# Column pairs of an MLP: first block, products of weight sums, second block, with ScalarE seeding the second block's accumulators

## The chip, the cores and the metric

The kernel runs on one core of a Trainium2 chip. The metric is the device time of one execution in microseconds. Engines are named as in the profile: PE is TensorE, DVE is VectorE, ACT is ScalarE, POOL is GpSimd, SP is SyncE, which issues most DMAs.

## The reference

Two layers of a decoder trunk on 256 tokens with 2048 channels, in f32. Each layer has three parallel token mixers (sparse attention, a convolution module, attention into 256 memory tokens), gates that merge them, an output projection, and an MLP. The change touches the MLP alone:

```python
D_MODEL = 2048
SEQ = 256
DEPTH = 2
FFN_DIM = 4 * D_MODEL
...
        h2 = rms_norm(x, norm2_g[l])
        x = x + jnp.square(jax.nn.relu(h2 @ w_up[l])) @ w_down[l]
```

## The kernel before

**Splits.** Every f32 operand of a product is split into a high part and a low part of type fp32r (`hi` and `lo` for weights, `hT_hi`/`hT_lo` and `bT_hi`/`bT_lo` for tokens), and a product is three matmuls: high by high, high by low, low by high. Weights arrive from DRAM in chunks of 1 MB (512 rows of the weight, 512 columns) in one of four slots of `raw`. A **unit** is half a chunk: two row tiles of 128. For each unit ACT copies the high part (`hi<-raw`), DVE subtracts it (`lo<-raw,hi`), and PE multiplies. `hi` and `lo` hold four units, so the parts of a unit can't be made before PE is done with the unit four earlier (semaphore `unit_done`). SP asks for a chunk when DVE has made the low parts of the slot's last user (`lo_ready`).

**MLP.** The 8192 hidden channels are worked off in four quarters of 2048 per layer (`qu`). A quarter has four steps `j`, each a pair of column blocks of 512: j = 0 and 1 multiply by w_up (up pairs; their result is squared behind a Relu, transposed and split into `bT_hi`, `bT_lo`), j = 2 and 3 multiply by w_down (down pairs; their result is scaled by `squared_rstd` and added to `x_tok`). The last quarter of layer 0 has its w_down half in the plain way, so there are 14 + 16 = 30 pairs.

**A pair** has two column blocks of eight units each, and saves matmuls on its first two units (`SEVEN` = 2) by Winograd's seven products of 2 x 2 blocks: the blocks are two halves of the tokens, two row tiles of a unit, and two column blocks. It needs four sums of tokens (`token_sums`, in the step before) and four sums of weights (`w_sum`, DVE; `w_sum_hi`, ACT; `w_sum_lo`, DVE), which the four products of weight sums read. Units 0 and 1 of the first column block have 6 matmuls, those of the second block 3, all others 12; the four products of weight sums have 6 each.

**PSUM** has eight banks of 512 columns. `acc[:, 1]` holds the first block's two token halves, `acc[:, 0]` the second's; `sc` and `tp` have two banks each. The products p1, p6, p7 and p5 of a pair stay in `sc` and `tp` banks. DVE puts the four sums of them into `u_sum` and adds those to the accumulators' results in the next pair (`rest_of_up_pair`, `rest_of_pair`).

**Order.** It is written out by hand: each engine has a program of its own that runs over the 16 units `i` of a pair, and tables of numbers say behind which unit a step stands on its engine. `PAIR_CHUNKS` gives the chunk order, in which the second block's first chunk stands third. The products of weight sums come behind the twelfth unit (`W_USED_AT` = 11). The sums of weights are made behind the low parts of units 6 to 9 (`W_SUMS_AT`). `HID_FILL` gives the units behind which PE transposes the squared hidden rows of the up pair before, four transposes for each of four quarters of them (k = 0 and 1 for the first block, 2 and 3 for the second); ACT and DVE take each group four units later into `bT_hi` and `bT_lo`. PE waits for these (`hidden_here`) ahead of units 0, 4 and 6 of the first block in step j = 2. Units are counted in the order in which PE works them off; those of the first block keep their number in the new order.

Of the kernel before, what the change touches and what calls it, by code (L numbers as in the profile page):

```python
# [202 lines left out]
PAIR_UNITS = [(b, 2 * c + i) for b, c in PAIR_CHUNKS for i in range(2)]  # L203
SEVEN = 2

# [6 lines left out]
W_SUMS_AT = [6, 7, 8, 9]  # L212
W_SPLIT_AT = [10, 11, 11, 11]
W_USED_AT = 11
R11_AT, U_AT = 13, [14, 15]
TOKEN_SUMS_AT, NORM_SUMS_AT = 6, 17
HID_FILL = [0, 1, 3, 4]
HID_SLOT = [0, 2, 3, 1]
HID_SQUARED_AT = [1, 4]


class Place:
# [53 lines left out]
def build(nc, x, mem, positions, norm1_g, w_in, q_norm_g, k_norm_g, mem_norm_g, w_mem_kv, mq_norm_g,  # L276
# [3 lines left out]
    with ctx:  # L280
# [67 lines left out]
        tokens = at("tokens", [P, 4, SEQ], S + 54 * kb)  # L348
        s_sum = at("s_sum", [P, 4, SEVEN, P], S + 58 * kb)
# [150 lines left out]
        first_copied = sem("first_copied")  # L500
        seven_free = sem("seven_free")
# [69 lines left out]
        def _(sp):  # L571
# [9 lines left out]
            def load_pair(pair, source, c0):  # L581
# [70 lines left out]
        def _(pe):  # L652
# [222 lines left out]
            def product(o, a_hi, a_lo, w_hi, w_lo, first, last):  # L875

                pe.matmul(o, a_hi, w_hi, start=first, stop=False)  # L877
                pe.matmul(o, a_hi, w_lo, start=False, stop=False)  # L878
                return pe.matmul(o, a_lo, w_hi, start=False, stop=last)  # L879

            def hidden_fill(i, qu, j):

                if i in HID_FILL:
                    k = HID_FILL.index(i)
                    if k % 2 == 0:
                        pe.wait_ge(hid_squared, here.next("hid"))
                    fill(("hid", qu, j, k), [u_sum[:, HID_SLOT[k], n * P:(n + 1) * P] for n in range(4)])

            def seven_products(l, qu, j):
# [5 lines left out]
                p1, p5, p6, p7 = sc_seen[:, 0], tp_seen[:, 0], tp_seen[:, 1], sc_seen[:, 1]  # L895
                rows0, rows1 = slice(0, P), slice(P, SEQ)
                for i, (b, u) in enumerate(PAIR_UNITS):
                    if i == 0:
                        pe.wait_ge(acc_free[1], here.next("acc1"))
                        if pair > 0:  # L900
                            pe.wait_ge(seven_free, pair)
# [1230 lines left out]
```

## Time and profile before

| | us |
|---|---|
| median of 3 runs | 2829.26 |
| lowest, highest | 2828.16, 2829.79 |
| profiled execution: span from first to last instruction | 2827.0 |
| PE busy in it | 2817.1 |
| DVE, ACT busy | 2063.3, 1558.7 |
| third pair (j = 2 of the first quarter) | 44.03 |
| fourth pair (j = 3) | 42.16 |

The profiled execution is one run of the program with the profiler on; its own time is not listed apart from its span, and the runs' median is 2.3 us above that span. A line of a timeline is an instruction with its start and duration, and in brackets how long its engine had been idle and what released it. Matmuls overlap: their durations add up to more than the time between their starts.

### The profile page before, as it was taken

Reading aid. Unit: us, or ns where it says so; the run is one execution under the profiler, and the core shown is the slowest. Engines: PE = TensorE matmul, PEld = TensorE weight load, DVE = VectorE, ACT = ScalarE, POOL = GpSimd, SP = SyncE. Lnnn points to the kernel's source line nnn. Section 1 sums busy time; section 2 is a strip of 40 time slices with the busy share of each in tenths; the row PEclk is TensorE's granted clock in tenths of the full one; section 3 lists DMA queues with packets and bytes.
Section 4 is the critical chain, followed back from the end, with each engine's and each line's share of the span. In section 5 each row is a group of like instructions: output and inputs, shape, how many; then the busy total and the mean of one; then the engine's idle time right before and its main releaser. Section 6 shows DMA issues by size and latency. Waiting matters only on the chain.

```text
span 2827.0 us, 32980 instructions
## 1 busy us (share of the span) xinstructions
PE 2817.1 (100%) x12924; PEld 2332.6 (83%) x12924; DVE 2063.3 (73%) x2247; ACT 1558.7 (55%) x2048; POOL 185.4 (7%) x205
## 2 busy tenths in 40 slices
PE   9999999999999999999999999999999999999999
PEld 7888888888888888888888888888888888888887
DVE  6688656556788888887656976555667887887887
ACT  6777644444554655555448776444455555455463
POOL 1124100000000000000002251000000000000000
PEclk9999999999999999999999999999999999999999
DMA  8655566755565565666566555667555655655645
GB/s 304 210 170 176 167 194 208 238 190 198 178 208 172 202 218 167 210 220 208 180 218 210 169 179 166 194 206 238 194 194 166 220 192 181 215 167 208 214 164 179
DMA packets 274795, 557.76 MB, mean 197 GB/s; under 512 B 13232, under 2 KB 13232, under 8 KB 272464
## 3 DMA queue, kind: packets, MB, share of 16 engines
q1 hardware_dynamic: 268896, 526.68, 55.3%
q0 software_dynamic: 5744, 28.97, 3.5%
q8 instruction: 102, 1.67, 0.2%
q14 instruction: 53, 0.43, 0.0%
HBM read 549.32 MB, written 6.29 MB: 197 GB/s over the span
## 4 chain that ended last, share of the span: by engine, by line
PE 99%; DMA 0%; ACT 0%; DVE 0%; issue 0%; SPq 0%; ACTq 0%; DVEq 0%
PE acc L670 17%; PE acc L672 17%; PE acc L671 16%; PE acc L879 13%; PE acc L878 13%; PE acc L877 13%; PE tp L683 3%; PE sc L879 1%; PE sc L878 1%; PE sc L877 1%; PE tp L878 1%; PE tp L877 1%; PE tp L879 1%; PE sc L733 0%; PE tp L763 0%; PE sc L730 0%
## 5 line engine op out<-in xcount | busy, mean ns | idle before, releaser
L1392 DVE TENSOR_TENSOR lo<-raw,hi 128x1024 fp32r<-128x1024 f32 (+1 forms) x528 | 648.5, 1232 | 491.2 <-ACT hi L1036 485.3
L1036 ACT ACTIVATE hi<-raw 128x1024 fp32r<-128x1024 f32 (+1 forms) x528 | 546.6, 1037 | 611.3 <-PE acc L672 588.4
L1286 ACT ACTIVATE hi<-raw 128x1024 fp32r<-128x1024 f32 x420 | 437.9, 1056 | 556.7 <-PE acc L879 359.7
L1681 DVE TENSOR_TENSOR lo<-raw,hi 128x1024 fp32r<-128x1024 f32 x420 | 509.7, 1221 | 107.1 <-ACT hi L1286 106.3
L670 PE MATMUL acc<-hi,hT 128*128 128x512 f32 x1280 | 509.4, 398 | 1.7 <-DVE lo L1392 1.7
L672 PE MATMUL acc<-hi,hT 128*128 128x512 f32 x1280 | 499.8, 390 | 0.0
L671 PE MATMUL acc<-lo,hT 128*128 128x512 f32 x1280 | 498.6, 390 | 0.0
L877 PE MATMUL acc<-hi,hT 128*128 128x512 f32 x800 | 312.2, 390 | 0.0
L879 PE MATMUL acc<-hi,hT 128*128 128x512 f32 x800 | 311.5, 389 | 0.0
L878 PE MATMUL acc<-lo,hT 128*128 128x512 f32 x800 | 311.4, 389 | 0.0
L672 PEld LDWEIGHTS acc<-hi,hT 128*128 128x128 f32 x1280 | 240.2, 188 | 51.7
L670 PEld LDWEIGHTS acc<-hi,hT 128*128 128x128 f32 x1280 | 240.5, 188 | 49.6 <-issue 2.1
L671 PEld LDWEIGHTS acc<-lo,hT 128*128 128x128 f32 x1280 | 240.8, 188 | 47.2
L877 PE MATMUL acc<-hi,bT_hi 128*128 128x512 f32 x700 | 273.0, 390 | 0.0
L879 PE MATMUL acc<-hi,bT_lo 128*128 128x512 f32 x700 | 272.5, 389 | 0.0
L878 PE MATMUL acc<-lo,bT_hi 128*128 128x512 f32 x700 | 272.4, 389 | 0.0
L670 PE MATMUL acc<-hi,bT_hi 128*128 128x512 f32 x512 | 203.7, 398 | 0.0
L672 PE MATMUL acc<-hi,bT_lo 128*128 128x512 f32 x512 | 199.9, 390 | 0.0
L671 PE MATMUL acc<-lo,bT_hi 128*128 128x512 f32 x512 | 199.5, 390 | 0.0
L877 PEld LDWEIGHTS acc<-hi,hT 128*128 128x128 f32 x800 | 150.2, 188 | 31.4
L879 PEld LDWEIGHTS acc<-hi,hT 128*128 128x128 f32 x800 | 150.2, 188 | 31.3
L878 PEld LDWEIGHTS acc<-lo,hT 128*128 128x128 f32 x800 | 150.2, 188 | 30.8
(331 smaller groups left out, 3951.0 us busy)
## 6 DMA issues: line engine op xcount, KB each, us to landing
raw<-in_w_in SPq DMA_DIRECT2D x159, 1024.0 KB, 5.0
raw<-in_w_up SPq DMA_DIRECT2D x128, 1024.0 KB, 6.0
raw<-in_w_down SPq DMA_DIRECT2D x128, 1024.0 KB, 5.5
raw<-in_w_out SPq DMA_DIRECT2D x32, 1024.0 KB, 5.2
raw<-in_w_mem_kv SPq DMA_DIRECT2D x16, 1024.0 KB, 5.1
raw<-in_w_attn_o SPq DMA_DIRECT2D x16, 1024.0 KB, 5.2
raw<-in_w_conv_o SPq DMA_DIRECT2D x8, 1024.0 KB, 5.1
raw<-in_w_mem_o SPq DMA_DIRECT2D x8, 1024.0 KB, 5.2
```

Of the source, the lines that this page charges most:

```text
L670: pe.matmul(o, a1, w1, start=first and dk == 0, stop=False)
L671: pe.matmul(o, a1, w2, start=False, stop=False)
L672: mm = pe.matmul(o, a2, w1, start=False, stop=last and dk == 1)
L683: mm = pe.transpose(tp[0:m, b, i, 0:k], tile, ident[0:k, 0:k])
L877: pe.matmul(o, a_hi, w_hi, start=first, stop=False)
L878: pe.matmul(o, a_hi, w_lo, start=False, stop=False)
L879: return pe.matmul(o, a_lo, w_hi, start=False, stop=last)
L1036: act.activation(hi[:, u % 4, :, 0:w], raw[:, c, 2 * (u % 2):2 * (u % 2) + 2, 0:w], ACT.Copy).then_inc(hi_ready, 1)
L1286: act.activation(hi[:, i % 4], raw[:, c, 2 * (i % 2):2 * (i % 2) + 2], ACT.Copy).then_inc(hi_ready, 1)
L1392: dve.tensor_tensor(lo[:, u % 4, :, 0:w], raw[:, here.ring[u // 2], 2 * (u % 2):2 * (u % 2) + 2, 0:w], hi[:, u % 4, :, 0:w].bitcast(F32), ...
L1681: ins = dve.tensor_tensor(lo[:, i % 4], raw[:, c, rows_], hi[:, i % 4].bitcast(F32), ALU.subtract)
```

## The change

The units of a pair are put in the order of its column blocks: eight units of the first, then the four products of weight sums, then eight units of the second (`PAIR_UNITS`; the loads of chunks keep their order, with other slots). One bank of `sc`, named `z`, first holds p1; ACT copies it into `u_sum[:, 0]`. The second product of weight sums accumulates onto it; ACT copies the bank into `acc[:, 0, 0]`. The third accumulates onto it again; ACT copies it into `acc[:, 0, 1]`, and for up pairs also into `u_sum`, as it does with p5. The second block's units accumulate onto these copies. PE waits for the copies (`second_copied` ahead of the last product of weight sums, `third_copied` ahead of the third unit of the second block). DVE's four sums in `u_sum` are dropped, the first block's results are added behind units 12 to 15 of the same pair (`first_half_of_up_pair`, and `first_half_of_pair`, which does the like for `x_tok`), and the second block's behind units 3 to 6 of the next. The sums of weights move to behind units 3 to 6, their low parts to behind units 6 and 7. The transposes of the hidden rows' first block move to behind units 14 and 15 of their own pair, those of the second to behind units 2 and 3 of the next; they are taken behind units 2, 3, 6 and 7. `tokens` and `s_sum` get buffers of their own for the two uses.

DVE, around units 6 and 7 in step j = 2 of the first quarter, before (`lo` are the units' low parts, `w_sum` the sums of weights, `bT_lo` the low parts of hidden rows):

```order
L1681 TENSOR_TENSOR lo<-raw,hi 128x1024 [waits hi_ready]
L1767 TENSOR_TENSOR w_sum<-raw 128x1024
L1681 TENSOR_TENSOR lo<-raw,hi 128x1024 [waits hi_ready]
L1767 TENSOR_TENSOR w_sum<-raw,w_sum 128x1024 [waits w_summed]
L1400 TENSOR_TENSOR bT_lo<-tp,bT_hi 128x4x128 [waits tp_hi]
L1681 TENSOR_TENSOR lo<-raw,hi 128x1024 [waits hi_ready]
L1767 TENSOR_TENSOR w_sum<-raw 128x1024
L1400 TENSOR_TENSOR bT_lo<-tp,bT_hi 128x4x128 [waits tp_hi]
L1681 TENSOR_TENSOR lo<-raw,hi 128x1024 [waits hi_ready]
L1767 TENSOR_TENSOR w_sum<-raw,w_sum 128x1024 [waits w_summed]
L1681 TENSOR_TENSOR lo<-raw,hi 128x1024 [waits hi_ready]
L1771 TENSOR_TENSOR w_sum_lo<-w_sum,w_sum_hi 128x1024 [waits w_sum_high]
```

The same place now, from the first sum of weights on:

```order
L1844 TENSOR_TENSOR w_sum<-raw 128x1024 [waits landed2]
L1737 TENSOR_TENSOR lo<-raw,hi 128x1024 [waits hi_ready]
L1844 TENSOR_TENSOR w_sum<-raw,w_sum 128x1024 [waits w_summed]
L1737 TENSOR_TENSOR lo<-raw,hi 128x1024 [waits hi_ready]
L1844 TENSOR_TENSOR w_sum<-raw 128x1024
L1737 TENSOR_TENSOR lo<-raw,hi 128x1024 [waits hi_ready]
L1454 TENSOR_TENSOR bT_lo<-tp,bT_hi 128x4x128 [waits tp_hi]
L1844 TENSOR_TENSOR w_sum<-raw,w_sum 128x1024 [waits w_summed]
L1848 TENSOR_TENSOR w_sum_lo<-w_sum,w_sum_hi 128x1024 [waits w_sum_high]
L1737 TENSOR_TENSOR lo<-raw,hi 128x1024 [waits hi_ready]
L1454 TENSOR_TENSOR bT_lo<-tp,bT_hi 128x4x128 [waits tp_hi]
L1848 TENSOR_TENSOR w_sum_lo<-w_sum,w_sum_hi 128x1024 [waits w_sum_high] x3
```

The last `bT_lo` (k = 3) stood behind three of the four sums and ahead of every low part of a sum; now all four sums and one low part stand ahead of it, and unit 7's low part too.

PE in the same pair, some of the instructions with waits, before (`tp<-ident,u_sum` are the transposes of hidden rows):

```order
L683 MATMUL tp<-ident,u_sum 128x128 [waits tp_free0,hid_squared]
...
L877 MATMUL acc<-hi,hidT_sum_hi 128x512 [waits lo_ready,tokens_ready,acc_free0]
...
L877 MATMUL acc<-hi,bT_hi 128x512 [waits lo_ready,tp_free1,tp_free0]
...
L877 MATMUL tp<-w_sum_hi,hidT_sum_hi 128x512 [waits w_sum_ready,tp_free1,tp_free0]
...
L877 MATMUL sc<-w_sum_hi,hidT_sum_hi 128x512 [waits w_sum_ready]
...
L877 MATMUL acc<-w_sum_hi,bT_hi 128x512 [waits w_sum_ready]
```

and now:

```order
L703 MATMUL tp<-ident,u_sum 128x128 [waits tp_free0,hid_squared]
...
L897 MATMUL acc<-hi,bT_hi 128x512 [waits lo_ready,tp_free1,tp_free0]
...
L897 MATMUL sc<-w_sum_hi,hidT_sum_hi 128x512 [waits w_sum_ready,first_copied,tokens_ready]
...
L897 MATMUL acc<-w_sum_hi,bT_hi 128x512 [waits w_sum_ready]
...
L897 MATMUL sc<-w_sum_hi,hidT_sum_hi 128x512 [waits second_copied]
...
L897 MATMUL acc<-hi,hidT_sum_hi 128x512 [waits lo_ready,acc_free0]
...
L897 MATMUL acc<-hi,bT_hi 128x512 [waits lo_ready,third_copied]
```

The short units of the second block (`acc<-hi,hidT_sum_hi`) moved from ahead of units 4 to 7 to behind the products of weight sums, and the copies' waits are new.

```diff
-PAIR_UNITS = [(b, 2 * c + i) for b, c in PAIR_CHUNKS for i in range(2)]
+PAIR_UNITS = [(b, u) for b in range(2) for u in range(UNITS)]
+UNIT_CHUNKS = [PAIR_CHUNKS.index((b, c)) for b in range(2) for c in range(CHUNKS)]
...
-W_SUMS_AT = [6, 7, 8, 9]
-W_SPLIT_AT = [10, 11, 11, 11]
-W_USED_AT = 11
-R11_AT, U_AT = 13, [14, 15]
+W_SUMS_AT = [3, 4, 5, 6]
+W_HIGH_AT = [5, 6, 7, 7]
+W_SPLIT_AT = [6, 7, 7, 7]
+SEVEN_AFTER = 7
+FIRST_COPIED_AT, SEEDED_AT = 6, 11
 TOKEN_SUMS_AT, NORM_SUMS_AT = 6, 17
-HID_FILL = [0, 1, 3, 4]
+HID_FILL = [14, 15, 2, 3]
+HID_TAKEN = [2, 3, 6, 7]
 HID_SLOT = [0, 2, 3, 1]
-HID_SQUARED_AT = [1, 4]
+HID_SQUARED = [14, 4]
...
-                        sp.wait_ge(lo_ready, units + (12, 16)[k - 4])
+                        sp.wait_ge(lo_ready, units + (12, 14)[k - 4])
+                    elif k < 7:
+                        sp.wait_ge(w_summed, 4 * pair + 4)
                     else:
-                        sp.wait_ge(w_summed, 4 * pair + 4)
+                        sp.wait_ge(lo_ready, units + 16)
...
+            def hidden_fills(i, qu, j):
+
+                if j < 2 and i in HID_FILL[:2]:
+                    hidden_fill(HID_FILL.index(i), qu, j)
+                if j in (1, 2) and i in HID_FILL[2:]:
+                    hidden_fill(HID_FILL.index(i), qu, j - 1)
...
-                p1, p5, p6, p7 = sc_seen[:, 0], tp_seen[:, 0], tp_seen[:, 1], sc_seen[:, 1]
+                z, p5 = sc_seen[:, 0], sc_seen[:, 1]
+                c11, c21, c12, c22 = acc[:, 1, 0], acc[:, 1, 1], acc[:, 0, 0], acc[:, 0, 1]
...
+                    if (b, u) == (1, SEVEN):
+                        pe.wait_ge(third_copied, pair + 1)
...
-                        mm = product(acc[:, 0, 0], s_hi[:, 3, u], s_lo[:, 3, u], *w[1], u == 0, False)
+                        mm = product(c12, s_hi[:, 3, u], s_lo[:, 3, u], *w[1], False, False, True)
...
-                    if i == W_USED_AT:
-                        emptied_before(2)
+                    hidden_fills(i, qu, j)
+                    if i == SEVEN_AFTER:
+                        t_w = [(w_sum_hi[:, k], w_sum_lo[:, k]) for k in range(4)]
+                        t_s = [(s_hi[:, k], s_lo[:, k]) for k in range(4)]
+                        pe.wait_ge(tokens_ready, SUMS_BEFORE[l] + 1 + (1 + qu if j >= 2 else 0))
+                        pe.wait_ge(first_copied, pair + 1)
+                        pe.wait_ge(w_sum_ready, 4 * pair + 2)
+                        for x in range(SEVEN):
+                            mm = product(z, t_s[1][0][:, x], t_s[1][1][:, x], t_w[1][0][:, x], t_w[1][1][:, x],
+                                         False, x == SEVEN - 1, True)
+                        mm.then_inc(second_made, 1)
+                        if pair > 0:
+                            pe.wait_ge(seven_free, pair)
                         if first_of_layer:
                             pe.wait_ge(sc_free[1], here.now("sc1") + 1)
                             pe.wait_ge(squared, (3 + 2 * l) * T * CB)
-                        for k, o in enumerate((p5, p6, p7, acc[:, 1, 1])):
-                            pe.wait_ge(w_sum_ready, 4 * pair + k + 1)
-                            for x in range(SEVEN):
-                                if k < 3:
-                                    t_hi, t_lo = s_hi[:, k, x], s_lo[:, k, x]
-                                else:
-                                    t_hi, t_lo = a_hi[:, 2 * x + 1, rows1], a_lo[:, 2 * x + 1, rows1]
-                                mm = product(o, t_hi, t_lo, w_sum_hi[:, k, x], w_sum_lo[:, k, x],
-                                             k < 3 and x == 0, x == SEVEN - 1)
+                        for x in range(SEVEN):
+                            product(p5, t_s[0][0][:, x], t_s[0][1][:, x], t_w[0][0][:, x], t_w[0][1][:, x],
+                                    x == 0, x == SEVEN - 1)
+                        pe.wait_ge(w_sum_ready, 4 * pair + 4)
+                        for x in range(SEVEN):
+                            product(c21, a_hi[:, 2 * x + 1, rows1], a_lo[:, 2 * x + 1, rows1],
+                                    t_w[3][0][:, x], t_w[3][1][:, x], False, x == SEVEN - 1)
+                        pe.wait_ge(second_copied, pair + 1)
+                        for x in range(SEVEN):
+                            mm = product(z, t_s[2][0][:, x], t_s[2][1][:, x], t_w[2][0][:, x], t_w[2][1][:, x],
+                                         False, x == SEVEN - 1, True)
                         mm.then_inc(w_sum_used, 1)
+                        pe.wait_ge(acc_free[0], here.next("acc0"))
...
+                for k, n in enumerate(W_HIGH_AT):
                     if i == n:
-                        if k == 2 and number:
-                            act.wait_ge(tokens_ready, number)
                         act.wait_ge(w_summed, 4 * pair + k + 1)
                         act.activation(w_sum_hi[:, k], w_sum[:, k], ACT.Copy).then_inc(w_sum_high, 1)
-                if i == U_AT[0]:
-                    act.activation(u_sum[:, 0], sc_seen[:, 0], ACT.Copy).then_inc(first_copied, 1)
+                if i == FIRST_COPIED_AT:
+                    if pair > 0:
+                        act.wait_ge(first_free, pair)
+                    act.activation(u_sum[:, 0], z, ACT.Copy).then_inc(first_copied, 1)
+                if i == SEEDED_AT:
+                    act.wait_ge(acc_free[0], acc0_use(l, qu, j))
+                    act.wait_ge(second_made, pair + 1)
+                    act.activation(acc[:, 0, 0], z, ACT.Copy).then_inc(second_copied, 1)
+                    act.wait_ge(w_sum_used, pair + 1)
+                    act.activation(acc[:, 0, 1], z, ACT.Copy).then_inc(third_copied, 1)
+                    if j < 2:
+                        act.activation(u_sum[:, 2], z, ACT.Copy).then_inc(parts_copied, 1)
+                        act.activation(u_sum[:, 3], p5, ACT.Copy).then_inc(parts_copied, 1)
...
-            def rest_of_up_pair(i, pair, qu, j, units):
-
-                if i == 0:
-                    dve.wait_ge(w_sum_used, pair + 1)
-                    dve.wait_ge(seven_free, pair + 1)
-                    step(add_to_u(0, acc[:, 1, 0]))
-                    step(add_to_u(2, acc[:, 1, 1]))
-                    settle()
-                    dve.sem_inc(acc_free[1], 1)
-                    dve.sem_inc(hid_summed, 1)
-                if i == 2:
+            def rest_of_up_pair(i, qu, j, units):
+
+                if i == 3:
                     dve.wait_ge(unit_done, units + 4)
+                    step(dve.tensor_tensor(u_sum[:, 1], acc[:, 0, 1], u_sum[:, 3], ALU.add))
                     step(add_to_u(3, acc[:, 0, 0]))
-                if i == 3:
-                    step(add_to_u(1, acc[:, 0, 1]))
                     settle()
                     dve.sem_inc(acc_free[0], 1)
+                    dve.sem_inc(seven_free, 1)
                     dve.sem_inc(hid_summed, 1)
-                for k, n in enumerate(HID_FILL):
-                    if i == n + EMPTY_AFTER:
+                for k, n in enumerate(HID_TAKEN):
+                    if i == n:
                         kts, cols = slice(8 * j + 4 * (k // 2), 8 * j + 4 * (k // 2) + 4), slice(k % 2 * P, (k % 2 + 1) * P)
                         here.next("fill")
                         take_low(("hid", qu, j, k), bT_lo[:, kts, cols], bT_hi[:, kts, cols])
 
-            def rest_of_pair(i, pair, b0, units):
+            def rest_of_pair(i, b0, units):
 
                 if i == 0:
-                    dve.wait_ge(w_sum_used, pair + 1)
-                    step(add_to_x(1, b0, acc[:, 1, 1]))
-                    settle()
-                    dve.sem_inc(acc_free[1], 1)
-                if i == 2:
+                    dve.wait_ge(x_new, here.now("x_new"))
+                    dve.sem_inc(first_free, 1)
+                if i == 3:
                     dve.wait_ge(unit_done, units + 4)
                     step(add_to_x(0, b0 + 1, acc[:, 0, 0]))
-                    dve.wait_ge(seven_free, pair + 1)
-                    step(add_to_x(0, b0, u_sum[:, 0]))
-                if i == 3:
+                if i == 4:
                     step(add_to_x(1, b0 + 1, acc[:, 0, 1]))
                     settle()
                     dve.sem_inc(acc_free[0], 1)
-                    step(add_to_x(0, b0 + 1, u_sum[:, 3]))
-                    add_to_x(1, b0, u_sum[:, 2]).then_inc(x_new, 1)
+                if i == 5:
+                    step(add_to_x(0, b0 + 1, sc_seen[:, 1]))
+                if i == 6:
+                    settle()
+                    add_to_x(1, b0 + 1, sc_seen[:, 1]).then_inc(x_new, 1)
                     here.next("x_new")
-                if i == 9:
-                    settle()
-                    add_to_x(1, b0 + 1, u_sum[:, 1]).then_inc(x_new, 1)
-                    here.next("x_new")
+                if i == 7:
+                    dve.wait_ge(x_new, here.now("x_new"))
+                    dve.sem_inc(seven_free, 1)
...
+            def first_half_of_up_pair(i, pair, ups):
+
+                if i == 12:
+                    dve.wait_ge(first_copied, pair + 1)
+                    dve.wait_ge(w_sum_used, pair + 1)
+                    step(add_to_u(0, acc[:, 1, 0]))
+                if i == 13:
+                    dve.wait_ge(parts_copied, 2 * ups)
+                    step(add_to_u(2, acc[:, 1, 1]))
+                    settle()
+                    dve.sem_inc(acc_free[1], 1)
+                    dve.sem_inc(first_free, 1)
+                    dve.sem_inc(hid_summed, 1)
...
-                if i == U_AT[0]:
-                    dve.wait_ge(first_copied, pair + 1)
-                    dve.wait_ge(w_sum_used, pair + 1)
-                    link(dve.tensor_tensor(u_sum[:, 1], tp_seen[:, 1], u_sum[:, 0], ALU.add))
-                    step(dve.tensor_tensor(u_sum[:, 2], sc_seen[:, 1], u_sum[:, 1], ALU.add))
-                if i == U_AT[1]:
-                    step(dve.tensor_tensor(u_sum[:, 3], tp_seen[:, 0], u_sum[:, 1], ALU.add))
-                    settle()
-                    dve.tensor_tensor(u_sum[:, 1], tp_seen[:, 0], u_sum[:, 2], ALU.add).then_inc(seven_free, 1)
```

## Rows read from the trace of the kernel before

**Rows 1.** The page: span, busy time of the engines, chain by engine
```profile
span 2827.0 us, 32980 instructions
PE 2817.1 (100%) x12924; PEld 2332.6 (83%) x12924; DVE 2063.3 (73%) x2247; ACT 1558.7 (55%) x2048; POOL 185.4 (7%) x205
PE 99%; DMA 0%; ACT 0%; DVE 0%; issue 0%; SPq 0%; ACTq 0%; DVEq 0%
```

**Rows 2.** Waits of PE: waited for, us in total, times, longest
```profile
PE acc L670 <- DVE lo L1392: 1.7, 1, 1.7
PE tp L683 <- DVE xg L1421: 0.9, 1, 0.9
```

**Rows 3.** Timeline of PE, third pair: start us, us, instruction
```profile
812.72 0.39 PE L877 MATMUL sc<-hi,bT_hi 128*128 128x512 f32 x1
812.95 0.39 PE L878 MATMUL sc<-lo,bT_hi 128*128 128x512 f32 x1
...
814.44 0.48 PE L877 MATMUL sc<-hi,bT_hi 128*128 128x512 f32 x1
814.76 0.40 PE L878 MATMUL sc<-lo,bT_hi 128*128 128x512 f32 x1
```

**Rows 4.** Windows: length, busy us of each engine (instructions), granted clock, DMA share, GB/s
```profile
0.00:20.00 20.00, 14.49 (x67) 12.56 (x68) 9.82 (x11) 8.97 (x14) 2.47 (x33) 1.00 0.91 303
...
812.72:856.75 44.03, 44.03 (x204) 36.49 (x202) 34.77 (x37) 23.79 (x27) 0.00 (x0) 1.00 0.54 191
856.75:898.91 42.16, 42.16 (x188) 34.92 (x186) 34.79 (x36) 19.84 (x21) 0.00 (x0) 1.00 0.58 200
```

**Rows 5.** Timeline of DVE, third pair
```profile
814.02 1.23 DVE L1681 TENSOR_TENSOR lo<-raw,hi 128x1024 fp32r<-128x1024 f32 x1 [0.40 <-ACT hi L1286]
815.16 0.68 DVE L1692 TENSOR_TENSOR u_sum<-acc,u_sum 128x512 f32<-128x512 f32 x1
...
825.40 0.68 DVE L1400 TENSOR_TENSOR bT_lo<-tp,bT_hi 128x512 fp32r<-128x512 f32 x1
826.00 1.22 DVE L1681 TENSOR_TENSOR lo<-raw,hi 128x1024 fp32r<-128x1024 f32 x1
827.13 1.22 DVE L1767 TENSOR_TENSOR w_sum<-raw 128x1024 f32<-128x1024 f32 x1
828.27 0.68 DVE L1400 TENSOR_TENSOR bT_lo<-tp,bT_hi 128x512 fp32r<-128x512 f32 x1
```

**Rows 6.** Timeline of ACT, third pair (L1311 is the Relu, L1313 the Square)
```profile
812.92 1.06 ACT L1286 ACTIVATE hi<-raw 128x1024 fp32r<-128x1024 f32 x1 [1.30 <-PE acc L879]
...
816.03 1.06 ACT L1311 ACTIVATE u_sum<-u_sum 128x1024 f32<-128x1024 f32 x1 [0.57 <-DVEq L1711]
817.12 1.06 ACT L1313 ACTIVATE u_sum<-u_sum 128x1024 f32<-128x1024 f32 x1
```

**Rows 7.** Timeline of DVE, fifth pair, around a place where it settles
```profile
901.57 0.74 DVE L1687 SCALAR_TENSOR_TENSOR x_tok<-acc,squared_rstd,x_tok 128x512 f32<-128x512 f32 x1
902.46 1.41 DVE L1687 SCALAR_TENSOR_TENSOR x_tok<-u_sum,squared_rstd,x_tok 128x512 f32<-128x512 f32 x2
```

**Rows 8.** Timeline of PE and ACT where PE waits for ACT
```profile
282.14 0.58 ACT L1043 ACTIVATE y_tok<-tp 128x512 f32<-128x512 f32 x1
...
282.86 0.63 PE L683 MATMUL tp<-ident,s_buf 128*128 128x128 f32 x4 [0.42 <-ACT y_tok L1043]
```

**Rows 9.** The page's DMA issues: engine, count, size, median us to landing
```profile
raw<-in_w_up SPq DMA_DIRECT2D x128, 1024.0 KB, 6.0
raw<-in_w_down SPq DMA_DIRECT2D x128, 1024.0 KB, 5.5
```

**Rows 10.** DMA issues of the stretch 856 to 942
```profile
raw<-in_w_up SPq DMA_DIRECT2D x12, 1024.0 KB, 7.4
```

**Rows 11.** Groups of ACT by line: mean ns of one, idle before
```profile
L1056 ACT ACTIVATE sc<-x_tok 128x512 f32<-128x512 f32 x32 | 19.2, 601 | 11.2 <-DVE xg L1421 10.7
...
L1297 ACT ACTIVATE u_sum<-sc 128x512 f32<-128x512 f32 x30 | 17.4, 580 | 0.0
```

More of the change, by code:

```diff
@@ L873, in merged_fill, with product, hidden_fill @@
                     fill(("merged", t), [merged[:, t, k * P:(k + 1) * P] for k in range(4)])
[L875 to L887, printed above, removed]
+            def product(o, a_hi, a_lo, w_hi, w_lo, first, last, seeded=False):
+                pe.matmul(o, a_hi, w_hi, start=first, stop=False, skip_group_check=seeded)
+                pe.matmul(o, a_hi, w_lo, start=False, stop=False, skip_group_check=seeded)
+                return pe.matmul(o, a_lo, w_hi, start=False, stop=last, skip_group_check=seeded)
+            def hidden_fill(k, qu, j):
+                if k % 2 == 0:
+                    pe.wait_ge(hid_squared, here.next("hid"))
+                fill(("hid", qu, j, k), [u_sum[:, HID_SLOT[k], n * P:(n + 1) * P] for n in range(4)])
+            def hidden_fills(i, qu, j):
[3 more added lines that the diff above has]
+                    hidden_fill(HID_FILL.index(i), qu, j - 1)
             def seven_products(l, qu, j):
@@ L1299, in hidden_of_pair, with hidden_squared @@
+            def hidden_squared(b, l, qu, j):
+                done = 2 * (2 * (l * (FFN // D) + qu) + j)
+                block = u_sum[:, b::2]
+                act.wait_ge(hid_summed, done + b + 1)
+                act.activation(block, block, ACT.Relu).then_inc(hid_above, 1)
+                act.wait_ge(hid_above, done + b + 1)
+                act.activation(block, block, ACT.Square).then_inc(hid_squared, 1)
             def hidden_of_pair(i, l, qu, j, with_sums):
-                done = 2 * (2 * (l * (FFN // D) + qu) + j)
@@ L1302, in hidden_of_pair @@
-                for k, n in enumerate(HID_FILL):
-                    if i == n + EMPTY_AFTER:
+                for k, n in enumerate(HID_TAKEN):
+                    if i == n:
                         kts, cols = slice(8 * j + 4 * (k // 2), 8 * j + 4 * (k // 2) + 4), slice(k % 2 * P, (k % 2 + 1) * P)
                         take_high(("hid", qu, j, k), bT_hi[:, kts, cols],
-                                  whole=tokens[:, :, cols] if with_sums and k < 2 else None)
-                for b, n in enumerate(HID_SQUARED_AT):
-                    if i == n:
-                        block = u_sum[:, b::2]
-                        act.wait_ge(hid_summed, done + b + 1)
-                        act.activation(block, block, ACT.Relu).then_inc(hid_above, 1)
-                        act.wait_ge(hid_above, done + b + 1)
-                        act.activation(block, block, ACT.Square).then_inc(hid_squared, 1)
+                                  whole=tokens[0][:, :, cols] if with_sums and k < 2 else None)
@@ L1812, in mlp @@
                         if i == 0:
-                            slots = here.pair_slots()
+                            slots = here.unit_slots()
                         split_of_pair(i, slots)
-                        if with_sums and i == TOKEN_SUMS_AT:
-                            token_sums(SUMS_BEFORE[l] + 2 + qu)
-                        side_of_pair(i, pair, slots, units, None if j < 2 else 2 * (j - 2))
-                        if with_sums and i == TOKEN_SUMS_AT + 3:
-                            sums_low(SUMS_BEFORE[l] + 2 + qu, hidT_sum_lo, hidT_sum_hi)
                     else:
```

139 lines of the change are left out of this document (86 added, 53 removed).

## The prediction

> **What bounds the kernel now.** I read the page's totals first, then the chain, then TensorE's waits, then stretches of the MLP. TensorE is busy for the whole span and the chain that ended last is 99% TensorE [rows 1]. A busy share alone says little, because matmuls overlap, so I look at the distance between starts: in the third pair of column blocks matmuls start every 0.23 us (812.72, 812.95) [rows 3]. The fourth pair has 186 of them for products and no transposes and takes 42.16 us, which is 0.2267 us each [rows 4]; I call this a slot. The third pair takes 44.03 us with as many and four groups of four transposes, so a group costs (44.03 - 42.16) / 4 = 0.47 us; the matmul behind one is followed after 0.32 us (814.44, 814.76), 0.09 more than a slot [rows 3]. Of TensorE's waits the longest is ahead of the first matmul of a product, and the MLP holds one kind, 0.9 us in all, at the transposes of xg [rows 2]. So **the pairs run at one matmul per slot**. With as many matmuls, the change can gain next to nothing; it can lose wherever it makes TensorE wait.
>
> **What the change does to TensorE's own work.** The numbers of matmuls and transposes are the same: a weight-sum product keeps its 6 matmuls, every unit its 3, 6 or 12, an up pair its four transpose groups. Value: 0 slots. VectorE and ScalarE trade work: a pair loses four VectorE sums of u_sum and gains two ScalarE copies (down) or four (up). Both have room over a whole pair (VectorE 34.8, ScalarE 19.8 to 23.8 of 42 to 44 us [rows 4]). What counts is who is late where: the weight-sum products come after eight units (84 slots, 19.05 us of a pair), where before they came after twelve (114 slots, 25.8 us), so VectorE has 6.8 us less to make the sums ready and puts them earlier.
>
> **The clock for what follows.** Units are counted in the new order, 0 to 7 in the first block, 8 to 15 in the second. Time 0 is the slot behind the last product of the pair before; in the rows of the third pair that is 812.72. ScalarE starts the high part of unit 3 at 0.20 (812.92) and VectorE its low part at 1.30 (814.02) [rows 5, 6], because that buffer is freed by the last unit of the pair before. On VectorE an operation of 1024 elements holds up the next by 1.14 us (814.02 to 815.16, 826.00 to 827.13), one of 512 by 0.60 (825.40 to 826.00) [rows 5], one on x_tok by 0.67 (two take 1.41 instead of 0.74); where it settles, the next starts 0.14 after the end (901.57 + 0.75 to 902.46) [rows 7]. A waiting TensorE starts 0.14 us after the end it waits for (282.14 + 0.58 to 282.86) [rows 8].
>
> **First new wait: the transposes of the second block's hidden rows (up pairs).** The first of them moves from behind unit 3 to behind unit 2, and of the two additions it needs, neither stands ahead of unit 3's low part any more; both come behind it. The chain: low part 1.30, additions 2.44 and 3.04, end 3.73; ScalarE's Relu 0.19 later (815.16 + 0.68 to 816.03) at 3.92; Square 1.09 later (816.03 to 817.12) at 5.01, end 6.07 [rows 5, 6]; TensorE could start at 6.21. It gets there at 0.47 (the first block's second group, now behind unit 15) + 24 slots = 5.91, and waits 0.3 us. With a signal as quick as ScalarE to VectorE's (812.92 + 1.06 to 814.02, 0.04) it would be 0.2; I take 0.25. The eight up pairs followed by this (those at j = 1) pay 8 x 0.25 = 2.0 us. At j = 2 it is part of the next wait, and in the one unpaired quarter three full units (8.2 us) cover it.
>
> **Second new wait: unit 6 of the first down pair (j = 2).** Its products read the hidden rows of the last transpose group, so TensorE waits there until VectorE has written their low half. Before, that was done at 828.27 + 0.68 = 828.95 [rows 5], and unit 6, behind 66 slots and four groups, started at 812.72 + 16.8 = 829.5: only 0.6 us to spare. Now unit 6 comes earlier, as the two short units no longer stand ahead of it: 60 slots + 3 groups = 15.0. And VectorE gets there later, as all four weight sums and the low part of one have moved ahead of that half. Its queue behind the second addition: low half 3.87, sum 4.47, unit 4 5.61, sum 6.75, unit 5 7.89, sum 9.03, unit 6 10.17, low half 11.31, sum 11.91, low part of a sum 13.05, unit 7 14.19, low half 15.33 to 16.01. TensorE can start at 16.15, 1.15 us late. ScalarE must have given its halves in time: the chunk that units 6 and 7 need is asked for at 2.5, when unit 3's low part is ready, and takes 5.5 us [rows 9], so it lands at 8.1; its high part, that of a sum (1.06 each), a copy (0.58) and the high half (0.58) end at 11.4 with no overlap, against 11.31. Where transfers crowd a load takes 7.4 [rows 10], and the wait grows to 2.9. I take 1.3, near the lower end, as this load is asked for alone, and 0.09 for the slower matmul behind a wait: 1.4 x 7 pairs = 9.8 us. Nothing gives that back, as TensorE has no slack elsewhere.
>
> **Places that I cost at nothing, and their cover.** Pairs j = 3 and j = 0 (15): the same count with four x_tok additions ends unit 7's low part at 15.7 against its slot at 16.3; cover 0.6 us. Pairs j = 1 with token sums (four small operations, about 1.7 us by the same gaps): 17.2 against 18.0. First copy of the running bank: ScalarE can start at 20.6, ends at 21.2, needed at 23.1. **Second copy**: the third product ends at 24.49, ScalarE starts 0.20 later and TensorE wants the bank at 25.85, behind two short units. No row copies PSUM to PSUM; PSUM to SBUF takes 0.580, SBUF to PSUM 0.601 us [rows 11]. With 0.6 and 0.14 for the signal it is there at 25.43 and costs nothing; if both are paid in full (1.18), at 26.0, and 30 pairs lose 0.25 each with the slow matmul. I take 0.6: one instruction passes its elements once. A gain is excluded, since a wait isn't below nothing. The removed waits (tp banks, seven_free ahead of a pair) show no time in rows 2 and give nothing back. ScalarE stands still at that copy from 21.2, with the high parts of units 12 and 13 queued behind it; these can't start before units 8 and 9 are done (25.4), and TensorE wants them at 31.3. SP's loads are asked for in the order of the units, the one counted above with the least to spare. The output at the end hangs on the same two additions.
>
> **The sum.** 2.0 + 9.8 = 11.8 us. The profiled span is 2827.0 us, 2.3 below the median of 2829.26; 2838.8 and the same 2.3 give **2841 us**, 0.42% more. Ends of the two waits with the usual load: 8 x 0.2 + 7 x 1.2 = 10 and 8 x 0.3 + 7 x 1.9 = 16 us, 2839 to 2845.
>
> **Rivals.**
> - *Not slower: VectorE is in time.* The late half misses by 1.15 us, just one operation out of twelve. If one of them needn't stand ahead of it, or unit 3's low part starts that much earlier, unit 6 doesn't wait; 15 x 0.25 = 3.8 us are left, or nothing if the first wait goes too: 2829 to 2833. It decides at 14.9 us for the end of the low half. For it: before, that half was in time by 0.6 us. Against: the whole queue stands in the order, and each of its steps in the rows.
> - *The second copy is late too*, by up to 0.25 in 30 pairs: 7.5 us more, 2846 to 2849. For it: no row has that copy; against: 0.4 us cover with either half.
> - *The load for units 6 and 7 lands late*, 7.4 us after its issue: 1.6 us more in 7 pairs, 11 us, 2852. For it: ScalarE waits for such loads now. Against: nothing else is under way then.
> - *The clock falls after the new waits.* Before, TensorE idled 1.70 us ahead of its first product [rows 2], and the granted clock of that stretch is 1.00, the level of 2.4 GHz [rows 4]. If instead one unit behind each of the 7 waits ran at 1.2 GHz, its 12 slots would double: 7 x 2.7 = 19 us, 2860. The Trainium skill (TensorE: Matmul & The Clock Gate, "A second HAM failure mode: psum-queue depth-cycling") tells of a kernel in which frequent short idle times between groups of matmuls made the clock swing between its two levels. By that rule it would be this rival; the trace so far doesn't bear it out.
> - *Faster*: only what is idle in the MLP now can go, under 1 us.
>
> **How the numbers follow.** A measurement of this kernel can't tell under about 0.2% (5.7 us) from no change. Forecast 0.66, second copy 0.09, late load 0.07, clock 0.03, in time 0.13, faster 0.02. Slower by over 0.2% (above 2834.9) is 0.66 + 0.09 + 0.07 + 0.03 = 0.85, the same 0.13, faster 0.02. The range takes in the forecast's ends, the second copy and the late load above, and the upper end of "in time" below: 2833 to 2852.
>
> **What would show it.** In the profile after, TensorE's waits should list transposes of u_sum behind ScalarE's Square, 8 to 15 times with 0.2 to 0.4 us, and products of the first down pair behind VectorE's bT_lo, 7 times with 1 to 1.9 us. Pairs j = 0 and j = 3 should still take 42.2 us. A wait behind ScalarE's copy into acc, 30 times, would show the second rival; a granted clock under 1 the fourth. I am wrong if unit 6 starts without a wait, or if waits show up in every pair.

## The result, and the profile after

The changed kernel takes 2842.49 us (median of 4 runs, 2841.36 to 2842.78) against 2828.71 of the kernel before in the same comparison (2827.73 to 2829.79): 1.0047 times as long, 95% interval 1.0033 to 1.0062. That is 13.8 us slower, where 11.8 had been worked out. One run of the kernel headed "Both" below took 7421.68 us, for a reason that is not known, and is left out of its ratio.

The page after: span, busy time of the engines, the chain by engine (before: [rows 1]).

```profile
span 2841.0 us, 33048 instructions
PE 2823.8 (99%) x12924; PEld 2331.3 (82%) x12924; DVE 1982.5 (70%) x2127; ACT 1615.6 (57%) x2140; POOL 184.9 (7%) x205
PE 96%; ACT 2%; DVE 1%; issue 0%; DMA 0%; DVEq 0%; SPq 0%; ACTq 0%
```

The trade is what the code says. PE has the same 12924 matmuls; VectorE lost 120 operations and 81 us, ScalarE gained 92 and 57 us. None of VectorE's 81 us shows as a gain in time. What is new is the 2% of ScalarE and the 1% of VectorE in the chain: somewhere PE now stands behind them.

Where is told by four consecutive steps of a quarter (j = 1, 2, 3 and the next 0), cut at the first product of each pair: length, busy us (instructions) of PE, PEld, DVE, ACT and POOL, granted clock, DMA share, GB/s. Of before, j = 2 and 3 stand in [rows 4]; j = 1 and the next j = 0 are the last two lines.

```profile
770.47:814.91 44.44, 44.32 (x206) 36.41 (x204) 34.35 (x38) 29.16 (x36) 0.00 (x0) 1.00 0.59 190
814.91:859.49 44.58, 43.75 (x197) 35.63 (x196) 32.63 (x33) 24.54 (x28) 0.00 (x0) 1.00 0.57 189
859.49:901.65 42.16, 42.16 (x187) 34.92 (x186) 32.19 (x32) 21.35 (x23) 0.00 (x0) 1.00 0.61 200
901.65:944.65 43.00, 43.00 (x196) 35.62 (x194) 31.26 (x31) 25.37 (x30) 0.00 (x0) 1.00 0.61 196
```

```profile
768.69:812.72 44.03, 44.03 (x203) 36.49 (x202) 37.12 (x43) 27.59 (x32) 0.00 (x0) 1.00 0.57 191
898.91:941.07 42.16, 42.16 (x188) 34.92 (x186) 34.59 (x36) 21.83 (x23) 0.00 (x0) 1.00 0.60 200
```

Two transpose groups of the hidden rows now stand at the end of the j = 0 pair, so 0.84 us of the j = 2 pair moved there (43.00 against 42.16); the four together had 44.03 + 44.03 + 42.16 + 42.16 = 172.38 us before and have 174.18 now. The clock is 1.00 in each. The j = 3 pair, with no transposes, is unchanged to the hundredth. The j = 1 pair has 0.4 too much, and the j = 2 pair 44.58 + 0.84 - 44.03 = 1.4. Eight of the one and seven of the other make 3.2 + 9.7 = 12.9 us.

PE's waits after: waited for, what ended the wait, us in total, times, longest.

```profile
PE acc L897 <- issue: 5.3, 7, 1.1
```

There are the seven, in the seven j = 2 pairs, but "issue" names no engine that PE waited for; it is found by putting the engines side by side. VectorE in the j = 2 pair that starts at 814.91 (before: [rows 5]); L1754 and L1748 are the two additions, L1844 the sums of weights, L1848 their low parts, L1454 the low halves of the hidden rows:

```profile
815.85 1.23 DVE L1737 TENSOR_TENSOR lo<-raw,hi 128x1024 fp32r<-128x1024 f32 x1 [1.31 <-ACT hi L1322]
816.99 0.68 DVE L1754 TENSOR_TENSOR u_sum<-acc,u_sum 128x512 f32<-128x512 f32 x1
817.59 0.68 DVE L1748 TENSOR_TENSOR u_sum<-acc,u_sum 128x512 f32<-128x512 f32 x1
818.61 0.69 DVE L1454 TENSOR_TENSOR bT_lo<-tp,bT_hi 128x512 fp32r<-128x512 f32 x1 [0.34 <-DVE u_sum L1748]
...
826.62 1.22 DVE L1844 TENSOR_TENSOR w_sum<-raw,w_sum 128x1024 f32<-128x1024 f32 x1
827.75 1.22 DVE L1848 TENSOR_TENSOR w_sum_lo<-w_sum,w_sum_hi 128x1024 fp32r<-128x1024 f32 x1
828.89 1.22 DVE L1737 TENSOR_TENSOR lo<-raw,hi 128x1024 fp32r<-128x1024 f32 x1
830.03 0.69 DVE L1454 TENSOR_TENSOR bT_lo<-tp,bT_hi 128x512 fp32r<-128x512 f32 x1
```

ScalarE's Relu and Square there (before: [rows 6]), and behind them PE at the transposes behind unit 2 and at unit 6:

```profile
818.55 1.06 ACT L1351 ACTIVATE u_sum<-u_sum 128x1024 f32<-128x1024 f32 x1 [0.84 <-DVEq L1759]
819.65 1.06 ACT L1353 ACTIVATE u_sum<-u_sum 128x1024 f32<-128x1024 f32 x1
```

```profile
820.26 0.39 PE L899 MATMUL acc<-hi,bT_lo 128*128 128x512 f32 x1
820.76 0.66 PE L703 MATMUL tp<-ident,u_sum 128*128 128x128 f32 x4
...
829.72 0.39 PE L899 MATMUL acc<-hi,bT_lo 128*128 128x512 f32 x1
830.82 0.47 PE L897 MATMUL acc<-hi,bT_hi 128*128 128x512 f32 x1 [0.70 <-issue]
```

Unit 6 starts at 830.82, 0.10 behind the end of the low half (830.03 + 0.69) and 1.10 behind the matmul ahead of it. The transposes start at 820.76, 0.05 behind the Square's end (819.65 + 1.06), 0.50 behind the matmul ahead of them instead of a slot of 0.23. This wait at the transposes, in all fifteen j = 1 and j = 2 pairs, is in no line of the waits: matmul ends are modelled, 820.26 + 0.39 = 820.65, and by them PE idles 0.11 us. The distance between starts shows it.

One j = 2 pair, the third, has 44.94 us, and its wait is the longest of the list, 1.1. There VectorE stood 0.69 us behind the two additions, where the other six pairs have 0.34, and all that follows came 0.35 later:

```profile
1167.29 0.69 DVE L1454 TENSOR_TENSOR bT_lo<-tp,bT_hi 128x512 fp32r<-128x512 f32 x1 [0.69 <-DVE u_sum L1748]
```

What made that gap longer is open.

### The profile page after: what moved, and what is told of

It is laid out like the page before. It is cut to its first block, busy times and chain, and to the rows that moved or that the text cites. A ratio compares the mean times of both kernels' runs of the same rounds, so it can differ in the third digit from the quotient of the medians.

```text
span 2841.0 us, 33048 instructions
## 1 busy us (share of the span) xinstructions
PE 2823.8 (99%) x12924; PEld 2331.3 (82%) x12924; DVE 1982.5 (70%) x2127; ACT 1615.6 (57%) x2140; POOL 184.9 (7%) x205
## 4 chain that ended last, share of the span: by engine, by line
PE 96%; ACT 2%; DVE 1%; issue 0%; DMA 0%; DVEq 0%; SPq 0%; ACTq 0%
PE acc L690 17%; PE acc L692 16%; PE acc L691 16%; PE acc L897 12%; PE acc L899 12%; PE acc L898 12%; PE tp L703 3%; PE sc L899 2%; PE sc L898 2%; PE sc L897 2%; DVE lo L1737 1%; ACT u_sum L1351 1%; ACT u_sum L1353 1%; ACT hi L1322 1%; PE sc L753 0%
```

## Experiments

All start from the changed kernel, and its time of 2842.5 is what "after" means below. The intervals reach 2.5 to 4 us to either side, so where two kernels differ by less than some 5 us, it is the lengths of the pairs in the traces that tell them apart.

**The fourth hidden piece (k = 3) a unit earlier.** The piece that unit 6 waits for is moved ahead of three operations of 1024 elements on VectorE; ScalarE makes its high half earlier too.

```diff
-HID_TAKEN = [2, 3, 6, 7]
+HID_TAKEN = [2, 3, 6, 6]
```

> Same work as the changed kernel; only the low half of the fourth hidden piece (k=3) is taken at unit 6 instead of unit 7, so it stands on VectorE and ScalarE ahead of the last weight sum, a low half of a weight sum and unit 7's low half (3 x 1.14 us of VectorE earlier). Theory (two waits; the second one is unit 6 of a down pair waiting for this piece): the 1.09 us gap ahead of unit 6 goes from 7 pairs, the 0.51 us gap behind unit 2 stays in all 15; 44.59 -> 43.6 in j=2 pairs, 7 x 0.99 = 6.9 us less than after: 2835.5 us, 6.5 to 7 over before. Rival A (VectorE has too much to do in the pair, whatever the order): unit 7 waits in place of unit 6, j=2 stays at 44.4 to 44.7 and the time at 2842. Rival B (ScalarE's added copies are the cause): 2842 too, with no wait moved.

Measured: 2835.4 us (11 runs), 1.0023 of before (1.0014 to 1.0032), 7.1 less than after. The j = 1 and j = 2 pairs:

```profile
769.43:813.86 44.43, 44.31 (x206) 36.40 (x203) 34.34 (x38) 29.15 (x36) 0.00 (x0) 1.00 0.59 190
813.86:857.46 43.60, 43.48 (x198) 35.70 (x196) 32.63 (x33) 24.53 (x28) 0.00 (x0) 1.00 0.56 193
```

44.43 stays, 44.58 becomes 43.60, as expected, with the same work on VectorE (32.63 us). VectorE's total isn't the bound (rival A), nor are the added copies, which are all still there (rival B): it is the place of this one piece in the queues.

**The transposes back by a unit.** This gives the Square the time of one unit more.

```diff
-HID_FILL = [14, 15, 2, 3]
+HID_FILL = [14, 15, 3, 4]
```

> The transposes of the second hidden block go back by one unit (behind units 3 and 4 instead of 2 and 3); all else as in the changed kernel. Theory: the Square (ends 5.80 us into the pair) is then in time, so the 0.51 us gap goes: j=1 pairs 44.43 -> 44.03, 8 x 0.40 = 3.2 us less. In j=2 pairs the second wait takes it over, since VectorE's row up to k=3 starts no earlier: 44.59 stays within 0.1. In sum 2839.3 us. Rival A and B: 2842; a second rival for this edit, that k=3's high half on ScalarE now comes later and unit 6 waits longer still: above 2842.5.

Measured: 2839.89 us (5 runs), 1.0036 of before (1.0023 to 1.0049), 2.6 less than after. The j = 1 and j = 2 pairs, and PE at unit 6:

```profile
770.37:814.46 44.09, 44.09 (x206) 36.48 (x203) 34.35 (x38) 29.15 (x36) 0.00 (x0) 1.00 0.59 191
814.46:859.04 44.58, 43.52 (x197) 35.71 (x196) 32.62 (x33) 24.41 (x28) 0.00 (x0) 1.00 0.56 189
```

```profile
828.91 0.39 PE L899 MATMUL acc<-hi,bT_lo 128*128 128x512 f32 x1
830.36 0.47 PE L897 MATMUL acc<-hi,bT_hi 128*128 128x512 f32 x1 [1.06 <-issue]
```

The j = 1 pair loses its wait (44.44 to 44.09, 0.34 in the mean of the eight, 2.7 us in all); the j = 2 pair gives back nothing, since unit 6 then waits that much longer (1.45 from start to start instead of 1.10). So in j = 2 the first wait is hidden in the second, and the two don't add there.

**The two additions ahead of unit 3's low part.** `rest_of_up_pair` issues them at unit 2, behind the first hidden piece, whose lines move ahead of them (not shown).

```diff
...
-                if i == 3:
+                if i == 2:
                     dve.wait_ge(unit_done, units + 4)
                     step(dve.tensor_tensor(u_sum[:, 1], acc[:, 0, 1], u_sum[:, 3], ALU.add))
                     step(add_to_u(3, acc[:, 0, 0]))
...
```

> Same work as the changed kernel; the two additions behind unit 2 of the hidden rows are issued ahead of unit 3's low half on VectorE instead of behind it. Theory: Relu and Square start about 0.9 us earlier, so the 0.51 us gap of the transposes becomes the plain 0.23 in all 15 pairs: j=1 pairs 44.43 -> 44.03, 8 x 0.40 = 3.2 us less. In j=2 VectorE's whole row of work up to k=3 starts 0.85 us earlier too, against a unit 6 that comes 0.4 earlier: of 1.39 us some 0.4 is left, 7 x 0.98 = 6.9 us less. Together 10 us less than after: 2832.5 us. Rival A (VectorE's total): unit 3's low half is late by the additions, a new gap at unit 3, 2842 or more. Rival B (ScalarE's copies): 2842.

Measured: 2838.33 us (6 runs), 1.0031 of before (1.0019 to 1.0042), 4.2 less than after, not 10. The j = 1 pairs did as expected; the j = 2 pairs did not:

```profile
770.21:814.31 44.10, 44.10 (x206) 36.48 (x204) 34.45 (x39) 29.15 (x36) 0.00 (x0) 1.00 0.58 191
814.31:858.65 44.34, 43.48 (x197) 35.70 (x196) 32.66 (x33) 24.52 (x28) 0.00 (x0) 1.00 0.57 190
```

The reason, in the j = 2 pair that starts at 987.91: SP's load for units 6 and 7, ScalarE at it and VectorE behind that.

```profile
990.70 0.37 SPq L614 DMA_DIRECT2D raw<-in_w_down  x1
```

```profile
995.86 1.06 ACT L1322 ACTIVATE hi<-raw 128x1024 fp32r<-128x1024 f32 x1 [1.21 <-DMA raw<-in_w_down]
...
998.25 0.59 ACT L1086 ACTIVATE bT_hi<-tp 128x512 fp32r<-128x512 f32 x1
```

```profile
998.87 0.69 DVE L1454 TENSOR_TENSOR bT_lo<-tp,bT_hi 128x512 fp32r<-128x512 f32 x1 [0.69 <-ACT bT_hi L1086]
...
1002.88 0.68 DVE L1454 TENSOR_TENSOR bT_lo<-tp,bT_hi 128x512 fp32r<-128x512 f32 x1
```

Unit 3's low part is also what frees the buffer of that load. Behind the additions it ends later, the load is issued 2.79 us into the pair (2.25 in the changed kernel), takes the same 5.1 us, and ScalarE stands 1.21 us for it (1.16 to 1.27 in the seven pairs). The third piece's high half is late, VectorE idles 0.69 us, and of the 0.85 expected for the fourth piece 0.15 is left (14.97 us into the pair instead of 15.12). The expectation had moved the additions past unit 3's low part without asking who waits for that.

**Both: the piece earlier, the additions ahead.**

```diff
-HID_TAKEN = [2, 3, 6, 7]
+HID_TAKEN = [2, 3, 6, 6]
...
-                if i == 3:
+                if i == 2:
                     dve.wait_ge(unit_done, units + 4)
...
```

> Both edits (k=3 taken at unit 6, the two additions ahead of unit 3's low half). Theory: neither wait is left, pairs at 42.99 (j=0), 44.03 (j=1), 43.2 (j=2), 42.16 (j=3), together the 172.38 us of before for a quarter: 2829 us, within 1.5 of before and not below it by more than 0.5, since TensorE's row of matmuls is the same length in both kernels. Rival A (VectorE's total): 2838 to 2842. Rival C (the change saves time elsewhere that the two waits had hidden): below 2827.

Measured: 2830.34 us (median of 11 runs), 1.0003 of before (0.9994 to 1.0012): no difference that can be measured, 12.2 less than after.

```profile
770.18:814.27 44.09, 44.09 (x206) 36.48 (x203) 34.43 (x39) 29.15 (x36) 0.00 (x0) 1.00 0.59 191
814.27:857.51 43.24, 43.24 (x198) 35.77 (x195) 32.55 (x33) 24.42 (x28) 0.00 (x0) 1.00 0.57 194
857.51:899.67 42.16, 42.16 (x188) 34.91 (x186) 32.18 (x32) 21.35 (x23) 0.00 (x0) 1.00 0.60 200
899.67:942.68 43.01, 43.01 (x196) 35.61 (x194) 31.41 (x32) 25.36 (x30) 0.00 (x0) 1.00 0.61 196
```

In all four PE's busy time is the length. Together 172.50 us against 172.38 before: with both waits gone the whole change is worth nothing, and what it moved from VectorE to ScalarE buys no time (rival C falls). The late load is still there, but does no harm in the j = 2 pairs, as the piece has three operations to spare. One j = 1 pair further on has 44.61 us: VectorE stood 0.69 us behind the additions there too, ScalarE then 1.54 for the load, and PE started unit 7 0.38 late.

**The piece earlier, the transposes back.** Two edits that took one wait each, put together.

```diff
-HID_FILL = [14, 15, 2, 3]
-HID_TAKEN = [2, 3, 6, 7]
+HID_FILL = [14, 15, 3, 4]
+HID_TAKEN = [2, 3, 6, 6]
```

> The changed kernel with k=3 taken at unit 6 and the transposes of the second hidden block back behind units 3 and 4: two numbers that set the order, nothing else. Theory: each of the two edits took away one wait alone (2835.4 and 2839.9 us), together they take both: pairs at 43.0, 44.1, 43.2 to 43.3, 42.16 and the time at 2829 to 2831, as with the two additions moved (2830.3). Rival (the load that came late when the additions were moved is what decides in the j=2 pairs): the Square's wait is gone from j=1 alone, j=2 at 43.6: 2832.5.

Measured: 2837.81 us (6 runs), 1.003 of before (1.0019 to 1.0042). Both expectations missed: the j = 2 pairs are as expected, the j = 1 pairs are worse than in any kernel so far.

```profile
944.46:989.64 45.18, 44.39 (x206) 36.41 (x204) 34.27 (x37) 29.26 (x36) 0.00 (x0) 1.00 0.56 186
989.64:1032.90 43.26, 43.26 (x198) 35.78 (x196) 32.63 (x33) 24.55 (x28) 0.00 (x0) 1.00 0.57 195
```

VectorE in the j = 1 pair, and PE's wait by the list of waits:

```profile
957.22 0.69 DVE L1454 TENSOR_TENSOR bT_lo<-tp,bT_hi 128x512 fp32r<-128x512 f32 x1 [0.96 <-ACT bT_hi L1086]
```

```profile
PE acc L897 <- DVE lo L1737: 5.5, 7, 0.8
```

The fourth piece is transposed a unit later and taken a unit earlier, so VectorE stands 0.96 us at it (until ScalarE's high half is there), with unit 7's low part queued behind it. In the pairs with token sums that low part has no such time to spare, and unit 7 waits instead. An operation that is put early in a queue must also find its inputs there.

**The second copy three times**, each behind the end of the one before, in all 30 pairs:

```diff
                     act.wait_ge(w_sum_used, pair + 1)
+                    act.activation(acc[:, 0, 1], z, ACT.Copy).then_inc(act_step, 1)
+                    act.wait_ge(act_step, here.next("act_step"))
+                    act.activation(acc[:, 0, 1], z, ACT.Copy).then_inc(act_step, 1)
+                    act.wait_ge(act_step, here.next("act_step"))
                     act.activation(acc[:, 0, 1], z, ACT.Copy).then_inc(third_copied, 1)
```

> The changed kernel with ScalarE's copy into the second block's accumulator of the last row pair (0.582 us) made three times one behind the other in all 30 pairs. It prices the cover of that copy, 0.58 us between its end and unit 10 by the trace with a semaphore of some 0.14 in it. Theory: two more copies and their waits are 1.4 to 1.6 us, of which 0.4 to 0.6 is covered: 0.9 to 1.1 us a pair ahead of unit 10, 30 pairs, 27 to 33 us: 2870 to 2875. Rival (unit 10 has more cover than the trace of one pair shows, or the stall is made good within the pair): 2842 to 2855.

Measured: 2867.81 us (4 runs), 1.0138 of before (1.0122 to 1.0153), 25.3 more than after, a little under the range expected. The copies, PE at unit 10, and its wait:

```profile
886.42 0.58 ACT L1341 ACTIVATE acc<-sc 128x512 f32<-128x512 f32 x1 [3.44 <-PE sc L899]
...
887.65 0.58 ACT L1345 ACTIVATE acc<-sc 128x512 f32<-128x512 f32 x1
```

```profile
887.36 0.39 PE L899 MATMUL acc<-hi,hidT_sum_lo 128*128 128x512 f32 x1
888.28 0.50 PE L897 MATMUL acc<-hi,bT_hi 128*128 128x512 f32 x1 [0.54 <-ACT acc L1345]
```

```profile
PE acc L897 <- ACT acc L1345: 16.2, 30, 0.5
```

The bank copy takes 0.58 us. Two more cost 1.23 (887.65 - 886.42), less than the 1.4 to 1.6 expected, and each pair is 0.83 longer (the j = 3 pair 42.99 instead of 42.16). From start to start unit 10 comes 0.70 too late (0.93 instead of a slot), so 0.53 of the 1.23 was covered; 30 x 0.83 = 25 us, as measured. The one copy of the change is thus hidden, by half a microsecond.

**The first sum of weights twice** in j = 0 and j = 3 pairs (`extra`), with a wait for its end.

```diff
...
+                        if k == 0 and extra:
+                            link(dve.tensor_tensor(w_sum[:, k], a, b, ALU.subtract))
                         dve.tensor_tensor(w_sum[:, k], a, b, ALU.subtract).then_inc(w_summed, 1)
...
```

> The changed kernel with VectorE's first sum of weights (1024 elements, 1.22 us, and a wait for its end of 0.14) made twice in the j=0 and j=3 pairs. It prices the cover of unit 7's low half, costed at nothing: 0.71 us between its end and unit 7 by the trace of the 13 of these pairs that also add to x. Theory: 1.36 to 1.4 us more on a queue without idle time from unit 3 to unit 7, 0.71 covered: 0.65 to 0.7 us a pair, 13 pairs, 8.5 to 9 us: 2851. Rival (VectorE has idle time there that the queue shows as cover elsewhere): 2842; rival (nothing is covered): 13 x 1.4 = 18 us, 2860.

Measured: 2851.78 us (4 runs), 1.0081 of before (1.0067 to 1.0095), 9.3 more than after. PE's new wait, and PE at unit 7 of a j = 3 pair:

```profile
PE acc L897 <- DVE lo L1737: 5.7, 13, 0.4
```

```profile
1052.91 0.39 PE L899 MATMUL acc<-hi,bT_lo 128*128 128x512 f32 x1
1053.74 0.50 PE L897 MATMUL acc<-hi,bT_hi 128*128 128x512 f32 x1 [0.44 <-DVE lo L1737]
```

Thirteen new waits, ahead of unit 7, in just the pairs with additions to x; such a pair is 0.74 longer (42.90 instead of 42.16), 13 x 0.74 = 9.6 us. The extra operation held the queue 1.25 us (1039.91 to 1041.16 on VectorE) and unit 7 came 0.60 late, from start to start (0.83 instead of a slot), so 0.65 was covered: these pairs have half an operation to spare.

## Why the prediction was right

- **No gain to be had.** Right: 81 us less on VectorE moved nothing, and the kernel with both waits gone is at 1.0003 of before.
- **The clock of the pair.** The matmul behind the last product of the pair before is at 814.55; from there VectorE's rows stand at 1.30, 2.44, 3.04, 4.06 and 15.48, where 1.30, 2.44, 3.04, 3.87 and 15.33 had been worked out. The one step that was off is the settle behind the additions (VectorE waits for the end of its own last operation, then sends signals): 0.34 us, where I had taken 0.14 from [rows 7]. The operation in [rows 7] has one signal behind it, these additions have three. The additions of before had two, and took 0.25 in a row that the prediction passed over:

```profile
816.09 0.69 DVE L1678 TENSOR_TENSOR lo<-raw,hi 128x512 fp32r<-128x512 f32 x1 [0.25 <-DVE u_sum L1692]
```

In the changed kernel an operation on x_tok with one signal still has 0.14 (907.02 + 0.75 to 907.91). So the gap goes with the number of signals; that they make it wasn't tried. The Square ended at 6.16 (6.07) and unit 6 started at 16.27 (16.15).

- **First wait.** The place and the engine are right, and it is paid in the j = 1 pairs alone, as the kernel with the transposes moved back showed. Its term was small by a quarter: 0.25 a pair, 2.0 us, for 0.34 and 2.7. The wait of 0.28 is within the bounds; the slower start behind it (the matmul behind the transposes came 0.42 after them, not 0.36) was not counted. That the transposes started at just the 6.21 worked out was luck: the Square ended 0.09 late, and PE followed in 0.05 instead of 0.14.
- **Second wait.** Right in place, count and size: 312.4 us in the seven j = 2 pairs after, 302.7 with both edits, 9.7 us for 9.8 (0.35 of it from the third pair's longer gap). The kernel with the piece taken earlier showed that its place in the order makes it. That the size fits so well is in part luck: the rows had given a wait of 1.15, and I took 1.3 for a load that might be late. In none of the seven pairs did ScalarE wait for that load; the longer settle put unit 6 0.12 later instead.
- **What the sum lacks.** 13.8 against 11.8: 0.7 is the first wait; 0.3 is that a j = 1 pair has 44.09 without any wait, in three kernels, against 44.03 to 44.08 before. The rest, about a microsecond, is within the spread of the runs (1.4 us after, 2.1 before).
- **Places costed at nothing.** All held: unit 7 in j = 0 and j = 3 with 0.65 to spare (0.6 predicted), the second copy with 0.53 (0.4). "0.6 us, one instruction passes its elements once" was right at 0.58.
- **Signs.** The list of waits did not show what was to be looked for: the transposes are in no line of it, and the seven waits of unit 6 stand there with 0.7 to 1.1 us, not 1 to 1.9, and without VectorE's name. The starts of matmuls and the experiments show both.
- **[rows 2].** Two readings of PE's waits before were wrong. The longest is another one, 3.0 us behind POOL's identity matrix before any product, and the 0.9 us at the transposes of xg are in no MLP but at the start of the program:

```profile
7.91 1.97 PE L683 MATMUL tp<-ident,xg 128*128 128x128 f32 x8 [0.85 <-DVE xg L1421]
```

So the pairs before held no wait at all. No term of the sum rests on it; it leaves still less for the rival "faster".

- **The rivals.** VectorE in time: no, the low half ended 15.48 + 0.69 = 16.2 us into the pair, and 14.9 was the limit. The late load was nearer than its 0.07 says: it landed at 991.32 + 5.1 = 996.4, and ScalarE came to it at 996.67. 0.3 us separated the changed kernel from that wait, and moving the additions used it up. The clock stayed at 1.00 in the pairs with and behind the waits, seven of 0.7 to 1.1 us and fifteen of 0.28. The swing between the two levels that the Trainium skill tells of, behind frequent short idle times (TensorE: Matmul & The Clock Gate, "A second HAM failure mode: psum-queue depth-cycling"), did not come of them.

## What to carry to other kernels

When a block of work is moved forward in a schedule, list on each engine what it now passes, and ask of each passed operation who waits for it: most of the loss came from one 0.68 us operation that was left behind three others, and two repairs that moved a piece without that question made a new wait (a load's buffer, an input not there yet). Work taken off an engine that does not set the pace need not be worth anything: here it was 81 us of VectorE, and no gain. Read starts of matmuls, not idle time, for waits shorter than the modelled tail of the matmul before.

## What the chip showed that was not expected

At the very start, before the first products, PE idles for some 2 us. In five of the nine profiled executions the first matmuls behind that run at half pace. In the changed kernel:

```profile
12.27 0.65 PE L690 MATMUL acc<-hi,hT 128*128 128x512 f32 x1 [2.33 <-DVE lo L1446]
12.71 0.63 PE L691 MATMUL acc<-lo,hT 128*128 128x512 f32 x1
```

The granted clock of the stretch from 12.40 to 15.40 is 0.50, the level of 1.2 GHz, and eight matmuls start 0.43 us apart. The kernel with the fourth piece earlier idled 2.38 us and started 0.23 apart at once; the one with the sum made twice idled 1.71 us and did ten matmuls at 0.43 apart, and there the clock row says 1.00 all the same. So neither the idle time nor the clock row told which would come, and what decides it stays open. It costs one to some two microseconds of a single profiled execution (1.6 in this one, nothing in that of before), which is why a difference of that size between two profiles should be looked for in the first pair's start before it is put down to a change.
